# Hybrid decoder step: the pooling branch moved from behind the heads into the norm, a ring of eight weight blocks, and the output projection behind each merge

### Which function is being tuned?

```
hn = rmsnorm(x);  proj = hn @ w_in             # [D=1024] -> a, z_pool, q, k, v, o, z_m, i, f, g_pool, g_mlstm
pooled = trailing mean of a over 2/4/8/16 positions - a          # 4 channel groups
y_pool = (pooled @ w_pool[g]) * pool_scale * silu(z_pool)
h = mlstm(q, k, v, i, f)                       # 4 heads of 512: C_t = f C + i k v^T, chunk by chunk, exact per token
y_mlstm = sigmoid(o) * headnorm(h) * silu(z_m)
u = sigmoid(g_pool) * (y_pool @ w_branch_pool) + sigmoid(g_mlstm) * (y_mlstm @ w_branch_mlstm)
y = rmsnorm(x + u @ w_out)
```

### What does the change do?

The pooling branch is computed first. Its half j = 0 is written into the norm: in step t PE transposes x tile t, projects `a` of tile t-1 and pools tile t-2. The half j = 1 follows, and the gate rows (now `gate_scans`, `gate_maxima`, `gate_decays`, `gate_columns` on DVE, `gate_logs`, `gate_exps` on ACT) are written between its tiles. PE begins only when the weights of the pooling (`wpl`, `hs`) are there, which POOL now loads first. The result of the pooling is put aside in DRAM (`ypsp`) and loaded for each merge group into `ypS`. The ring has 8 blocks. The output of each group of tiles follows the second merge of the next group; `xr` has two buffers in place of three. The memset of `QM` moves behind the norm, and the states' first use on DVE waits until all that was put aside has landed, since these buffers share SBUF.

The core of the diff:

```diff
-    NSLOT = 7
+    NSLOT = 8
+    for j in range(2):
+        blocks.append((("a", j), w_in, 0, C_A + 512 * j))
+        blocks.append((("zp", j), w_in, 0, C_ZP + 512 * j))
     for h in range(NH):
...
# PE
+        def pooling_first():
+            for t in range(19):
                 if t < 17:
+                    x_transpose(t)
+                if 1 <= t <= 17:
+                    e.wait_ge(act_tp, tp_done(("x", t - 1)))
+                    if (t - 1) % 4 == 0:
+                        gates((t - 1) // 4 - 1 if t > 1 else 4)
+                    tokens("a", 0, t - 1)
+                if t >= 2:
+                    pool_step(0, t - 2)
+        def pooling_second():
+            for t in range(18):
+                if t < 17:
+                    tokens("a", 1, t)
+                if t == 9:
+                    decays()
+                if t > 0:
+                    pool_step(1, t - 1)
+                if t == 9:
+                    columns()
...
+                e.wait_ge(ypS_in, 64 * (5 * j + i + 1))
                 for kc in range(8):
-                    ins = e.matmul(out=b[:, 0:n], lhsT=w[:, kc, dc * 128:(dc + 1) * 128], rhs=ypT[:, kc, 512 * g:512 * g + n], start=(kc == 0), stop=(kc == 7))
+                    ins = e.matmul(out=b[:, 0:n], lhsT=w[:, kc, dc * 128:(dc + 1) * 128], rhs=ypS[:, kc, 0:n], start=(kc == 0), stop=(kc == 7))
...
+        e.wait_ge(wpl_in, 16)
+        e.wait_ge(hs_in, 32)
+        pooling_first()
+        pooling_second()
...
+        for i, g in enumerate(MERGE_ORDER):
+            merge(0, i, g)
+        for i in range(6):
+            if i < 5:
+                merge(1, i, MERGE_ORDER[i])
+            if i > 0:
+                for t in tiles_of(MERGE_ORDER[i - 1]):
+                    output(t)
...
# DVE
+        def pooling_second():
+            for t in range(1, 18):
+                if t == 3:
+                    gate_scans()
+                if t == 5:
+                    gate_maxima()
+                if t == 8:
+                    gate_decays()
+                pool_out(1, t - 1)
+                if t == 9:
+                    gate_columns()
...
+        e.wait_ge(Cp_out[1], 32)
+        for i, g in enumerate(MERGE_ORDER):
+            merge(0, i, g)
...
# POOL, chunks 14 and 16 of a head
             if c == 14:
-                load(5 * h + 7)
+                load(5 * h + 12)
             if c == 16:
-                for l in range(5 * h + 8, 5 * h + 12):
+                for l in range(5 * h + 13, 5 * h + 17):
                     load(l)
...
# SP, first half
+        for t in range(19):
+            if t + 3 < 17:
+                x_tile(t + 3)
+            if t == 1:
+                rows_out(0, 0)
+            if t >= 2 and (t - 2) % 4 == 0:
+                yp_spill(0, t - 2)
```

More of the change, by code:

```diff
@@ L181, in build @@
     wg = keep("wg_t", [128, 8, 36], BF16)
-    wpl = keep("wpl_t", [128, 4, 2, 256], BF16)
-    offs_hs = place[0]
-    hs = [keep("hs%d" % i, [120, D], BF16) for i in range(2)]
     wcol = keep("wcol", [128, 136])
@@ L219, in build @@
     G3 = keep("G3", [36, NTOK])
+    assert place[0] <= 229376, place[0]
     place[0] = free0
```

524 lines of the change are left out of this document (291 added, 233 removed).

### Where does the old version spend its time?

The page is one execution under the profiler, slowest core; times in us unless marked ns, Lnnn a source line. Parts: engine busy times, 40 slices in busy tenths (PEclk is TensorE's granted clock), DMA queues, the critical chain, the costliest instruction groups (busy, mean ns, idle before and its releaser), DMA issues.

```text
span 1762.7 us, 27954 instructions; the slowest of 8 cores (1746.9 to 1762.7 us)
## 1 busy us (share of the span) xinstructions
PE 1514.7 (86%) x8404; PEld 686.3 (39%) x8404; DVE 826.2 (47%) x1459; ACT 698.8 (40%) x1323; POOL 414.2 (24%) x387
## 2 busy tenths in 40 slices
PE   2349999968999995999994999996999999889995
PEld 1233444433434442344442344443545444434442
DVE  2245566553666561756662655753333222212245
ACT  3524555543565552555552555553222111101122
POOL 4103343332333341433342333432000000000011
PEclk9759999987999997999997999997999999989998
DMA  9923565597655587656679455667130521561156
GB/s 194 205 65 98 147 163 149 148 199 110 162 154 143 149 190 132 159 141 156 152 177 175 123 150 145 164 158 151 28 48 1 103 96 48 108 114 48 48 186 226
DMA packets 130954, 234.20 MB, mean 133 GB/s; under 512 B 11227, under 2 KB 50011, under 8 KB 130794
## 3 DMA queue, kind: packets, MB, share of 16 engines
q1 hardware_dynamic: 89822, 193.01, 39.8%
q0 software_dynamic: 40992, 39.41, 16.5%
HBM read 182.74 MB, written 89.79 MB: 155 GB/s over the span
## 4 chain that ended last, share of the span: by engine, by line
PE 62%; DMA 12%; DVE 11%; issue 7%; ACT 5%; POOL 2%; SPq 1%; DVEq 0%; ACTq 0%; POOLq 0%
PE PJ L491 22%; PE PJ L499 8%; DMA ring<-w_in 5%; PE CU L550 4%; PE CU L734 2%; PE PJ L734 2%; PE SN L734 2%; DVE yln L1083 2%; DVE st L1155 2%; ACT GR L911 2%; PE NUM L499 2%; DMA xt<-xp 2%; PE CU L499 2%; DMA xr<-xp 2%; POOL sm L1287 2%
## 5 line engine op out<-in xcount | busy, mean ns | idle before, releaser
L491 PE MATMUL PJ<-ring,hnT 128*128 128x512 bf16 (+1 forms) x2272 | 553.8, 388 | 59.6 <-DMA ring<-w_in 59.4
L491 PEld LDWEIGHTS PJ<-ring,hnT 128*128 128x128 bf16 (+1 forms) x2272 | 215.6, 101 | 314.2 <-issue 105.5
L1073 DVE SCALAR_TENSOR_TENSOR Css<-Css,decb,CU 128x512 f32<-128x512 f32 x256 | 180.0, 745 | 85.5 <-PE CU L550 83.8
L1063 DVE SCALAR_TENSOR_TENSOR Cst<-Cst,decb,CU 128x512 f32<-128x512 f32 x256 | 179.5, 743 | 72.4 <-PE CU L544 71.1
L1282 POOL TENSOR_SCALAR to<-to 128x512 f32<-128x512 f32 x64 | 95.6, 1494 | 473.8 <-ACT to L816 473.8
L874 ACT ACTIVATE Cbf<-Cst,decb 128x512 bf16<-128x512 f32 x256 | 177.1, 716 | 18.4 <-DVE Cst L1061 18.4
L499 PE MATMUL PJ<-hnT,ring 128*128 128x512 bf16 (+1 forms) x728 | 162.0, 377 | 7.2 <-ACT qT L816 7.2
L1267 POOL CAST Csb<-Css 128x2048 bf16<-128x2048 f32 x64 | 120.8, 1887 | 0.0
L911 ACT ACTIVATE GR<-zs,sm 128x512 f32<-128x512 f32 x64 | 46.2, 722 | 185.1 <-POOL sm L1287 185.1
L499 PEld LDWEIGHTS PJ<-hnT,ring 128*128 128x128 bf16 x728 | 69.6, 100 | 93.4 <-issue 16.9
L1285 POOL TENSOR_TENSOR zs<-to,zs 128x512 f32<-128x512 f32 x64 | 80.9, 1264 | 69.0 <-ACT zs L816 69.0
(11 more groups left out here) (251 smaller groups left out, 2005.5 us busy)
## 6 DMA issues: line engine op xcount, KB each, us to landing
Css<-sC SPq DMA_DIRECT2D x64, 1024.0 KB, 10.2
C_s<-Css SPq DMA_DIRECT2D x64, 1024.0 KB, 7.1
ring<-w_in POOLq DMA_DIRECT2D x28, 1024.0 KB, 27.7
yTs<-ysp SPq DMA_DIRECT2D x32, 512.0 KB, 6.7
xt<-xp SPq DMA_DIRECT2D x16, 512.0 KB, 8.4
ysp<-yTb SPq DMA_DIRECT2D x16, 512.0 KB, 2.6
xr<-xp SPq DMA_DIRECT2D x16, 512.0 KB, 5.4
y_p<-xo SPq DMA_DIRECT2D x16, 512.0 KB, 3.4
```

What stands on the lines that cost most here:

```text
L491: ins = e.matmul(out=b[0:nt(t), :], lhsT=hnT[:, kc, c0:c1], rhs=w[:, kc, :], start=(kc == 0), stop=(kc == 7))
L1063: e.scalar_tensor_tensor(out=cst[:, dc, :], in0=cst[:, dc, :], scalar=decb[:, 4 * c + h:4 * c + h + 1], in1=CU[n % 2][:, :], op0=ALU.mult, ...
L1073: e.scalar_tensor_tensor(out=cst[:, dc, :], in0=cst[:, dc, :], scalar=decb[:, dcol:dcol + 1], in1=CU[n % 2][:, :], op0=ALU.mult, op1=ALU.a ...
```

### How fast was the old version?

| | |
|---|---|
| median of 3 runs | 1764.94 us (1763.26 to 1889.15) |
| the profiled execution | 1764.23 us, of which the span of its slowest core is 1762.7 us |
| PE busy | 1514.7 us (86%) |
| DVE, ACT, POOL busy | 826.2, 698.8, 414.2 us (47%, 40%, 24%) |
| moved by DMA | 234.20 MB, mean 133 GB/s |

### What happened to the run time?

The edit saved 2.7% of the run time.

The changed kernel took 1719.16 us in the median of 4 runs (1709.66 to 1801.33), the kernel before 1765.26 on the same chip. The ratio is **0.9733, 95% interval 0.9704 to 0.9763**: faster by 2.7%. The profiled execution has a span of 1714.5 us (core 4), against 1762.7 us before: 48.2 us less where the prediction's sum said 62.

A forecast was written before the change was run, and what follows sets the result against it. PE bounds every long stage, with gains only between stages; 121 - 3 - 165.8 + 26 - 25.5 - 8 - 7 = -62, so 1764 - 62 = 1702 us. Within 1680 to 1725: 0.58; range 1662 to 1742.

The forecast's parts named there:

- The way to the first `k`: From the start to the first head's first k: at 246.5 in place of 125.22, +121 us.
- PE's start: PE waits for the pooling's weights and begins at 32 us in place of 18.84; bounds 26 and 40.
- First half: Norm woven with pooling j = 0: 96 us of PE work plus 15 of waits and low clock, ending at 143.
- Second half: Pooling j = 1 with gate rows between: 78 + 14 + 9 = 101 us, plus 2.4 for draining and q.
- Heads: Eight ring blocks save 8.5 us at each of three head passages, -25.5; first k at full clock, -3.
- First merge: PE waits at the merge's start for ypS, landing at 1237: +26 us, bounds 17 and 34.
- Second merge: At its begin two ring blocks must come, not three: -8 us after the ypS load; bounds -2 and -11.
- Output: 12 tiles stand between merge groups, 5 behind: 73.6 us for 81.2, -7.
- rivals 1 and 2: Low clock in the woven half, +81, 1783, chance 0.06; in both halves, another +64, 1847, chance 0.04.
- Rival 3: In the first half each step waits for its x, so nothing is hidden: +45, 1747 us; chance 0.08.
- Rival 4: Waits only move: z +15, output's stores and loads +12, late ypS +8, 1737 us; chance 0.12.
- Rival 5: Better hiding: gate rows free -14, PE begins at 26 -6, few x waits -10, 1672 us; chance 0.12.

The follow-up runs named there:

- serial: The changed kernel with its first half taken apart: norm first, then the first half of the pooling in one piece; ratio to the kernel before 0.9927.
- spilllater: The changed kernel with SP's stores of a group's pooling result one step later, behind the next x tile's load; ratio to the kernel before 0.9722.
- castfirst: The changed kernel with DVE's cast of pooled ahead of the next x tile's scaling in steps with a group; ratio to the kernel before 0.9687.
- ring7early: The changed kernel with 7 ring blocks, o's and z's loads issued at the begin of POOL's chunk 16; ratio to the kernel before 0.9748.
- outend: The changed kernel with the second merge in one piece and the 17 output tiles behind it; ratio to the kernel before 0.9759.
- ring7: The changed kernel with 7 ring blocks in place of 8, loads put off by one block each; ratio to the kernel before 0.9945.
- gateslater: The changed kernel with the gate rows' reductions, maxima, exponentials, decays and columns later in the second half; ratio to the kernel before 0.9703.
- yboth: The changed kernel with the first merge group's loads of ypS and yTs ahead of the last head's stores; ratio to the kernel before 0.9650.
- zearly: The changed kernel with the next head's z load issued at the begin of POOL's work on chunk 16; ratio to the kernel before 0.9553.
- best: The changed kernel with zearly, castfirst, gateslater, yboth, later waits for pooling weights, and the last merge group ahead of the third group's output; ratio to the kernel before 0.9308.

### Why was the prediction right, and where it was not?

The sum was -62 us; the spans differ by -48.2, and the ratio of 0.9733 makes 47 us of 1765. The sum is thus 14 us too good. The way to the first `k` came out 12.4 us longer than forecast and the second merge 12.9; the heads, the first merge and the output won back 4.7, 2.8 and 3.9. That the time lies well inside the range is in part the luck of these signs.

- **PE's start: 32, measured 36.05.** The mechanism holds: PE's first wait is ended by `wpl`. The term was undersized by 4 us; the bound was 40.
- **First half: 96 + 15 = 111, measured 115.4.** That the work of 96 us hides the chain holds (serial: some 30 us dearer). The step that failed is where a late tile of x is felt: the prediction put it at PE's transposes, for tiles 5, 10 and 14, through SP's wait in `yp_spill`. The transposes wait 1.49 us for tile 5, put at 3, and 1.33 at most from step 6 on; the 3.17 and 3.56 us waits are at the mixes, since DVE's scaling of tiles 11 and 15 stands ahead of a cast. The prediction had weighed DVE by its mean, 2.9 us a tile against PE's 5.6, and not by the order of its work. spilllater shows that SP's wait was not the cause, castfirst that with DVE's order changed the waits at the mixes go.
- **Second half: 101 + 2.4, measured 107.2.** The wait for the cast of tile 4 was put at 9 us and is 10.09. `columns` takes 4.36 and not 7.23 us. The 5 us for ACT's exponentials show nowhere: between 163 and 246 us PE has no wait that ACT ends. What was missing is the seam between the halves (2.95 us for `abf` on ACT) and matmuls at half clock behind the waits: 3.57, 3.62 and 3.60 us for 1.9, three times.
- **Heads: -25.5 and -3, measured -33.2.** The wait moved from o to z and stayed about 12 us the first time, as said; it then shrank to 10.71 and 7.87. What the prediction did not ask is why z has to wait, and whether o needed an eighth block (ring7early).
- **First merge: +26, measured +23.2.** Right in place and cause: `ypS` ends a wait of 19.19 us. (From 1212.1 to 1237 are 25 us and not 24, so its own terms make 27.)
- **Second merge: -8, measured +4.9.** This is the step that failed most. The ring's part was right: the wait for `wbm` fell from 9.37 to 2.43, and is 12.74 again with seven blocks. But "less the `ypS` load on the same engines" was a cost of nearly the whole gain: with one `ypS` the next group's load has only the small group's `bm` as its cover, 3.95 us of wait, then the lower clock and 2.89 us for DVE. Up to the end of the first `bm` the merge is no more than 0.4 us shorter than before. The rest of the miss is the small group: behind four output tiles on DVE it takes 12.8 us in place of 7.5, and the prediction had no term for that.
- **Output: -7, measured -10.9.** The size is near, the mechanism was wrong: the output without the weave is 6 us shorter too, with `fg` and x issued earlier, and the weave, net, won nothing (outend).

**The rivals.** The low clock of rivals 1 and 2 shows nowhere as a state of a half (0.97 and 0.89). The rule that the prediction weighed is that of the Trainium skill, page "TensorE: Matmul & The Clock Gate", section "A second HAM failure mode: psum-queue depth-cycling": where PE cycles through banks, idle moments between the groups can make the clock swing. The trace does not agree for the woven half, where the clock stands at 0.97 with six banks in turn. Rival 3 is refuted by serial. Rival 4, waits that only move, was partly true: at the second merge and at DVE. Rival 5, better hiding, falls with PE's start at 36.05 and the 10.09 us that the gate rows cost.

The wait at z comes back at each head's end. The Trainium skill, page "Perfetto Trace Analysis", section "Optimization Strategy", reads such a repeated gap on the engine that should be full as a possible want of buffers. The runs agree by half: taking a block away costs 27.3 us in the heads (ring7), but the place of the issue gives as much back without one (ring7early), so the number of buffers and the order of the loads have to be told apart by a run.

### What carries over to other kernels?

Where PE waits for a load, ask first where its issue stands in the issuing engine's program, and move it to the point where its buffer comes free: that was worth 36 us in the heads, where another buffer was worth 27, and 21 at the merge. On an engine that works in order, put what PE waits for ahead of what may itself wait for data. When work is woven in, count what stands behind it on the evacuating engine: the woven output saved 4.7 us and cost 5.2.

### What did the runs show of the hardware that I had not expected?

- The 34 small matmuls of `columns` took 4.36, 6.72 and 7.23 us in the traces of the changed kernel, of gateslater and of the kernel before, behind waits of 1.53, 1.53 and 1.00 us, which do not tell them apart. The granted clock over them does: 0.88, 0.55 and 0.50. A duration read from one trace is not a constant of the instruction.
- In yboth 3 MB issued by SP from 1301.22 to 1305.03 had landed by 1319.14, beside POOL's four ring loads; in the changed kernel 1 MB issued from 1313.02 on behind these had landed by 1333.01. The earlier loads took their time from the ring: `wbm`, issued at 1302.81 in yboth, landed 22.67 us later, where it took 14.82 in the changed kernel. And `yTs`, issued on SP's queue just after `wbm` on POOL's, landed before it: between two queues the order of issue alone does not decide.
- With the waits at the heads' ends gone, the granted clock of the heads is 1.00 in zearly and best, against 0.97 in the changed kernel, and the heads gave back more than the waits themselves: 36.5 us in zearly for waits of 30.9.
